# Two row stores moved from ScalarE's queue to SyncE's, and the GELU argument moved ahead of the scan, in the S5 stage of a two-block kernel

## The edit

The stores of the two gate rows leave ScalarE's queue, where they stood before the wait for the last part, and go to the end of SyncE's S5 program, behind a wait for `rows_ready` and ahead of SyncE's loads for the mLSTM stage. In VectorE's loop over c, `argument(c - 1)` is put ahead of `scan(c)` instead of behind it.

```diff
@@ def sp(e):
             load_chunks(e, N, 4)
+            e.wait_ge(rows_ready, 1)
+            e.dma_start(rows_dram[8:12, :], neg_max[:, :]).then_inc(rows_stored, 16)
+            e.dma_start(rows_dram[12:16, :], neg_m[:, :]).then_inc(rows_stored, 16)
@@ def act(e):
             for n in range(KT):
-                if n == KT - 1:
-                    e.wait_ge(rows_ready, 1)
-                    e.dma_start(rows_dram[8:12, :], neg_max[:, :]).then_inc(rows_stored, 16)
-                    e.dma_start(rows_dram[12:16, :], neg_m[:, :]).then_inc(rows_stored, 16)
                 e.wait_ge(parted, n + 1)
@@ def dve(e):
                 rotate(c)
+                argument(c - 1)
                 scan(c)
-                argument(c - 1)
                 gelu(c - 1)
```

## The program it belongs to

```python
def s5_branch(u_b, z_b, ..., D_skip, w_glu, b_glu):
    ...
    bu_re = jnp.einsum('blgn,gpn->blgp', u, bb_re)
    bu_im = jnp.einsum('blgn,gpn->blgp', u, bb_im)
    ...
    _, _, s_re, s_im = lax.associative_scan(combine, (a_re_b, a_im_b, bu_re, bu_im), axis=1)
    y = (jnp.einsum('blgp,gnp->blgn', s_re, C_re) - jnp.einsum('blgp,gnp->blgn', s_im, C_im) + D_skip * u)
    y = jax.nn.gelu(y.reshape(Bsz, L, S5_WIDTH)).astype(u_b.dtype)
    y = y * jax.nn.sigmoid(y @ w_glu + b_glu)
    return y * jax.nn.silu(z_b)

def second_block(x, ...):
    ...
    merged = g[..., :D_MODEL] * y_a + g[..., D_MODEL:] * y_b
    h = h + rmsnorm_2(merged @ w_o, norm_post_g)
```

## Where the time went without the edit

| what | value |
|---|---|
| time, median of 3 runs | 3629.43 us (3627.54 to 3630.05) |
| profiled execution, its own time | 3629.43 us |
| span of its profile | 3627.7 us |
| busy share: TensorE matmuls, VectorE, GpSimd, ScalarE | 94%, 48%, 41%, 21% |
| granted clock of TensorE from 2640 to 2700 us, from 2700 to 2740 us | 1.00, 0.75 |
| mean of one split on GpSimd, high part and low part | 1983 ns and 2551 ns |
| loads of three mLSTM chunks issued by SyncE | from 2750.58 to 2763.33 us |
| landing of a 512 KB gate part `s_Gw`, of a store to `part_dram`, medians | 4.4 us and 5.3 us |

### One profiled run, no edit

The page is one execution under the profiler, slowest core; times in us unless marked ns, Lnnn a source line. Parts: engine busy times, 40 slices in busy tenths (PEclk is TensorE's granted clock), DMA queues, the critical chain, the costliest instruction groups (busy, mean ns, idle before and its releaser), DMA issues.

```text
span 3627.7 us, 39512 instructions
## 1 busy us (share of the span) xinstructions
PE 3407.7 (94%) x15717; PEld 2780.3 (77%) x15717; DVE 1737.9 (48%) x1806; ACT 766.5 (21%) x1122; POOL 1485.8 (41%) x723
## 2 busy tenths in 40 slices
PE   8999889999999998988999999998987988989898
PEld 6777677888888887777888888886876776767686
DVE  3444424433332358776323233359665656465542
ACT  4333322000000043244000000031121313223111
POOL 3111655333433454445433433456642232313264
PEclk9999999999999999999999999999998999999999
DMA  4110032111111131113111111143214010101133
GB/s 153 41 30 27 18 121 83 47 48 51 46 47 51 52 122 41 58 47 122 52 52 46 46 52 46 52 133 88 64 53 131 30 55 23 55 17 49 35 122 105
DMA packets 244366, 227.94 MB, mean 63 GB/s; under 512 B 8940, under 2 KB 206228, under 8 KB 244264
## 3 DMA queue, kind: packets, MB, share of 16 engines
q1 hardware_dynamic: 224480, 180.32, 16.6%
q10 hardware_dynamic: 19784, 46.22, 3.8%
HBM read 188.65 MB, written 33.64 MB: 61 GB/s over the span
## 4 chain that ended last, share of the span: by engine, by line
PE 72%; DVE 14%; ACT 5%; issue 4%; POOL 3%; DMA 1%; ACTq 1%; DVEq 0%; SPq 0%; POOLq 0%
PE ps L357 23%; PE ps L359 22%; PE ps L358 22%; PE ps L587 1%; DVE lru_xc L1599 1%; POOL Y L666 1%; DMA part_dram<-s_Gw 1%; PE ps L2406 1%; PE ps L1032 1%; ACT b_junk L470 1%; DVE Y L712 1%; POOL w_lo L347 1%; ACTq L2041 1%; DVE ml_st_lo L2635 0%; DVE ml_st L2631 0%
## 5 line engine op out<-in xcount | busy, mean ns | idle before, releaser
L345 POOL TENSOR_TENSOR w_hi<-raw,one_col 128x1024 fp32r<-128x1024 f32 x275 | 545.3, 1983 | 1855.5 <-PE ps L359 1831.7
L357 PE MATMUL ps<-H_hi,w_hi 128*128 128x512 f32 x2720 | 1084.9, 399 | 44.9 <-ACT Y L1116 7.2
L359 PE MATMUL ps<-H_hi,w_lo 128*128 128x512 f32 x2720 | 1064.4, 391 | 0.0
L358 PE MATMUL ps<-H_lo,w_hi 128*128 128x512 f32 x2720 | 1063.6, 391 | 0.0
L347 POOL TENSOR_TENSOR w_lo<-raw,w_hi 128x1024 fp32r<-128x1024 f32 x275 | 701.4, 2551 | 21.6
L357 PEld LDWEIGHTS ps<-H_hi,w_hi 128*128 128x128 f32 x2720 | 514.1, 189 | 156.0 <-issue 21.9
L359 PEld LDWEIGHTS ps<-H_hi,w_lo 128*128 128x128 f32 x2720 | 513.2, 189 | 108.7
L358 PEld LDWEIGHTS ps<-H_lo,w_hi 128*128 128x128 f32 x2720 | 514.1, 189 | 101.8 <-issue 1.9
L359 PE MATMUL ps<-w_hi,ffn_f_lo 128*128 128x512 f32 x704 | 273.9, 389 | 0.0
L357 PE MATMUL ps<-w_hi,ffn_f_hi 128*128 128x512 f32 x704 | 273.9, 389 | 0.0
L358 PE MATMUL ps<-w_lo,ffn_f_hi 128*128 128x512 f32 x704 | 273.9, 389 | 0.0
(11 more groups left out here) (475 smaller groups left out, 4742.8 us busy)
## 6 DMA issues: line engine op xcount, KB each, us to landing
raw<-in_w_in SPq DMA_DIRECT2D x49, 512.0 KB
raw<-in_ffn_w_gate SPq DMA_DIRECT2D x44, 512.0 KB
raw<-in_ffn_w_up SPq DMA_DIRECT2D x44, 512.0 KB
raw<-in_ffn_w_down SPq DMA_DIRECT2D x44, 512.0 KB
b_X<-x_dram SPq DMA_DIRECT2D x24, 512.0 KB, 5.5
x_dram<-Y SPq DMA_DIRECT2D x24, 512.0 KB, 5.0
raw<-in_ev_w_in SPq DMA_DIRECT2D x17, 512.0 KB
x_dram<-Y ACTq DMA_DIRECT2D x16, 512.0 KB, 3.4
```

Of the source, the lines that this page charges most:

```text
L345: pool.tensor_tensor(w_hi[s][:, :n], raw[s][:, :n], one_col[:, :].broadcast_to([P, n]), ALU.mult).then_inc(split_hi, 1)
L357: pe.matmul(o, l_hi, r_hi, start=first, stop=False)
L358: pe.matmul(o, l_hi, r_lo, start=False, stop=False)
L359: return pe.matmul(o, l_lo, r_hi, start=False, stop=last)
```

## Measured

New time over old: 1.0086, so slower.

| | before | after |
|---|---|---|
| time, median | 3629.47 us (3627.54 to 3633.19, 6 runs) | 3661.51 us (3656.68 to 3664.14, 6 runs) |
| ratio | | 1.0086, 95% interval 1.0075 to 1.0096 |
| span of the profile | 3627.7 us | 3657.8 us |

A forecast was written before the change was run, and what follows sets the result against it. The prediction took TensorE, nearly always busy in S5, to wait for the later last scan: 7.1 + 1 (earlier groups) + 1.5 (clock) + 2 (late mLSTM loads) - 1 (freed DMA) = 10.6 us, so 3640 us, range 3634 to 3648.

The forecast's parts named there:

- The way to 3633 us: Strongest way to not slower: freed DMA time brings mLSTM start forward 3.4 us, clock and earlier groups cost nothing; same 0.24.
- the prediction's own bound for it: Gate products waiting for DMA: 1.5 MB leave that stretch, which can give back up to 3 us, likely 1.

## Review

### Why the prediction was wrong

The prediction was 3640 us with a range of 3634 to 3648; the kernel took 3661.51 us. It had the direction right and the size wrong by a factor of three (10.6 us against 32), and it put 7.1 of its 10.6 us at the last scan, where only 12.2 of the 32 us arose.

**The main cause.** Putting the argument of the GELU ahead of the scan on VectorE makes each scan wait for ScalarE's square, which stands behind sixteen DMA issues (10.2 us of ScalarE's time). At c = 1 VectorE idles 7.1 us for it. The scan then starts when GpSimd has taken up its own work, and its operations, six of the eight of 0.69 us each, take up to 2.8 us. The scan lasts 16.1 us instead of 6.1, and TensorE waits for it 6.7, 6.7 and 8.8 us at c = 1, 2 and 3, where it did not wait before. With the argument moved alone the kernel took 3661.4 us, all of the loss. With the square put ahead of the DMA issues it took 3633.9 us, in the same order on VectorE. With GpSimd's work beside the scans of c = 1 and, in part, c = 2 cut, the argument's move cost 15.8 us (3634.9 against 3619.1; 14.2 us by the two ratios) instead of 31.6: about half of the loss needs GpSimd's work beside the scans. In the profiles of that pair the groups c = 1 and 2 cost 2.3 us instead of 19.9.

**Step by step.**

1. *The last scan has 1.1 us of slack and will end after the square and the argument, so TensorE waits about 7.1 us.* Right in kind. The wait was 8.8 us: the scan, kept at 6.1 us in the prediction, lasted 9.7, as two of its operations fell beside a split on GpSimd, and TensorE came 1.8 us later after the square than before. The group cost 12.2 us in all, the rest being TensorE at a lower clock (step 3).
2. *The two groups before it have 2 to 3 us of slack, so they cost 0 to 2 us in all.* This is the step that failed. The slack was there, 3.4 us of it (the scan of c = 1, at its old length, would have ended at 2582.2 us, and TensorE came at 2585.6), but the length was taken from a place where GpSimd was idle, while in its new place the scan lies beside GpSimd's own work, its `powers_of_b` and the splits of weight chunks. From one `whole` (VectorE's first operation on the output turned back by TensorE, once for each c) to the next the time rose from 48.0 to 58.0 us, from 48.2 to 58.1 and from 32.3 to 44.5 us, so the groups c = 1 and 2 cost 19.9 us instead of 1. Of these 19.9 us, 13.4 are waits for the scans and 6.5 the lower clock of step 3. The prediction named slower VectorE operations beside GpSimd but gave them at most 2 us for both groups; the scans of these groups are 10 us longer each. The profile of the kernel before had the price: its first scan (c = 0), beside GpSimd's work, took 16.2 us, the other three 6.1.
3. *The new idle brings TensorE's low clock back, 1 to 2 us.* Right in kind, too small. From `whole` of c = 0 to that of c = 3 the time grew by 32.0 us, of which TensorE's three new waits are 22.2 us; the other 9.9 us are TensorE working longer on the same matmuls, 3.3, 3.2 and 3.4 us in the three groups. They are part of the 19.9 and 12.2 us above, not beside them. After the wait at c = 1 the granted clock was 0.50 from 2592 to 2597 us and 0.85 from 2597 to 2602 us (1.2 GHz, then both levels), where it had been 1.00. There are three such waits, not one.
4. *The late loads of the mLSTM stage cost 2 us and the freed DMA time gives 1 back.* Both were mis-sized, and their sum is about nothing. With the stores moved alone the kernel took 3629.0 us, ratio 0.9998 (0.9988 to 1.0007). TensorE waited 5.9 us for the first mLSTM split, and waits of 5.0 and 2.6 us shrank to 1.5. From TensorE's first matmul on the gated output to VectorE's multiplication of the last part with its gate it was 49.7 us before and 46.7 us with the stores moved alone, now behind TensorE and not behind DMA: 3.0 us given back instead of 1 (in the kernel after it is 46.4 us, 2763.91 to 2810.31). From there to the start of the mLSTM stage it was 5.0 us before and 7.9 us with the stores moved: 2.9 us lost instead of 2. The way to 3633 us took 3.4 us as the gain, though the prediction's own bound for it was 3.

On the mechanism of step 2 the Trainium skill, page "SBUF — State Buffer", section "Who interferes with whom", says that a VectorE instruction with two SBUF inputs contends with a GpSimd instruction that reads SBUF, and that whichever comes first keeps the shared port pair for its whole instruction. The trace agrees: the operations of the scan have two SBUF inputs, and beside splits of 2.22 and 2.67 us they take 2.38 and 2.83 us and end 0.56 and 0.55 us after them, one by one. The page's rule would have told a reader of the diff to ask what GpSimd does at the scan's new time.

**Left open.** What the late square alone would cost, with GpSimd silent at all three scans, was not measured. In the pair with GpSimd's work cut the group c = 1, whose scan took 6.6 us, cost nothing; c = 2 and 3, with full splits still beside their scans, cost 2.2 and 12.3 us. So it should be less than the 15.8 us of that pair, but no run shows it. Why the granted clock was also low (0.66 from 2679 to 2684 us) at the start of the large product z2 after, following an idle time of 2.0 us that before left it at 1.00, is not explained by any run. It was as low there (0.68) with the argument moved and GpSimd's work cut, and 1.00 with the square put ahead of the DMA issues.

### What to carry to other kernels

A duration read from a trace belongs to the place where it was read: before an operation of VectorE is moved, look at what GpSimd does at its new time, not only at who waits for it. A second instance of the same work elsewhere in the trace may have the price: here the scan of c = 0, at 16.2 us. When two pieces of work on one engine swap places, ask what the one that now comes first waits for: here an argument of 2 to 3 us brought a wait of 7 us with it, in front of the piece that TensorE was waiting for.

### What the runs showed that I had not expected

The lengthening works one operation at a time: eight short VectorE operations beside long GpSimd ones cost up to one GpSimd operation each, so 6.1 us of work became 16.1 us. With GpSimd's powers and part of its splits in the S5 stage cut, the kernel before gained 10 us (3619.1 us, ratio 0.9973): the first scan, c = 0, took 6.1 us instead of 16.2, and TensorE's 9.2 us wait for it was gone.
